# Attention values with 64-column value blocks as weights and transposed probabilities moving

### Which function is being tuned?

```python
m = jnp.maximum(jnp.maximum(s_loc.max(-1, keepdims=True), s_ctx.max(-1, keepdims=True)), sink_l)
p_loc = jnp.exp(s_loc - m)
p_ctx = jnp.exp(s_ctx - m)
denom = p_loc.sum(-1, keepdims=True) + p_ctx.sum(-1, keepdims=True) + jnp.exp(sink_l - m)
o = jnp.einsum('bnhgqk,bnkhd->bnqhgd', p_loc / denom, vw) + jnp.einsum('bnhgqk,bchd->bnqhgd', p_ctx / denom, v_ctx.astype(f32))
```

### What does the change do?

The product with the values is turned around. Before, the transposed probabilities (128x128) were the weights and 64 columns of values moved; the result had queries on the partitions. Now a block of 64 value columns is the weights and the 128 columns of transposed probabilities move; the result has the head's 64 dimensions on the partitions, one head of the pair in each half, and the matmuls of the two heads alternate key tile by key tile. So one call handles a whole pair, in even steps. The output needs no transpose any more; in its place the reciprocal denominators, spread to 64 columns for each head (`rden_b`), are transposed by TensorE, copied from PSUM to SBUF (`rden_t`) and multiplied by VectorE. `probT` has four buffers in place of two. GpSimd takes over the sum of sink and denominator, the shift of the sink (one exponential on ScalarE for a pair in place of two) and the low part `xlo`; its query low parts are spread over the loop. One semaphore replaces the two per-layer ones of the Fourier part.

```diff
@@ -180,8 +180,11 @@
                   for v in range(KV_HEADS)] for b in range(2)]
         vatt = place("vatt", [P, TOK // P, P], f32, zt[0])
         prob = place("prob", [P, 2, 640], f32, t0 + 3072)
-        probT = place("probT", [P, 2, 640], f32, t0 + 3072 + 5120)
-        otok = place("otok", [P, 2, P], f32, t0 + 3072 + 10240)
+        probT = [place(f"probT{b}", [P, 640], f32, at)
+                 for b, at in enumerate((t0 + 3072 + 5120, t0 + 3072 + 7680, zt[2], zt[3]))]
+        rden_b = place("rden_b", [P, 2, P], f32, t0 + 3072 + 10240)
+        rden_t = place("rden_t", [P, 2, P], f32, t0)
+        oatt = [place(f"oatt{b}", [P, P], f32, zt[2 + b] + 2560) for b in range(2)]
 
         wfin = place("wfin", [P, D], f32, x0)
         osb = place("osb", [P, 2, D], f32, x0 + D * 4)
...
@@ -311,7 +314,10 @@
         s_ptc = [sem(f"att_pt_ctx{l}") for l in range(DEPTH)]
         s_av = [sem(f"att_av{l}") for l in range(DEPTH)]
         s_o = [sem(f"att_out{l}") for l in range(DEPTH)]
-        s_oT = [sem(f"att_outT{l}") for l in range(DEPTH)]
+        s_rT = [sem(f"att_rdenT{l}") for l in range(DEPTH)]
+        s_es = sem("att_sink_shifted")
+        s_ee = sem("att_sink_exp")
+        s_rb = sem("att_rden_ready")
         s_dv = sem("dve_chain")
         s_ac = sem("act_chain")
         s_wf = sem("wfin_loaded")
@@ -442,6 +448,14 @@
             return len(att_units(l)) // GROUP
 
 
+
+        def f1_count(l, tt):
+
+            return l * (TOK // P) + tt + 1
+
+        def pair_count(l, pr):
+
+            return sum(len(att_units(a)) // 2 for a in range(l)) + pr + 1
 
         turn_order = [4, 5, 0, 3, 1, 2]
         fwd, bwd = [4, 5, 0, 1, 2, 3], [5, 4, 3, 2, 1, 0]
@@ -626,12 +640,40 @@
                     for half in range(2):
                         low(ak_lo[v][HD * half:HD * half + HD, :], z[own, AK_T, :], ak_hi[v][own, :]
                             ).then_inc(s_kl[l], 1)
-                for t in range(GROUP):
-                    for v in range(KV_HEADS):
-                        own, oth = slice(HD * v, HD * v + HD), slice(HD - HD * v, 2 * HD - HD * v)
-                        st = aq_st[t % 2][v]
-                        pool.wait_ge(s_qh[l], KV_HEADS * t + v + 1)
-                        low(st[oth, 0:tq], z[own, AQ_T + t, 0:tq], st[own, 0:tq]).then_inc(s_ql[l], 1)
+
+                def query_low(t, v):
+
+                    own, oth = slice(HD * v, HD * v + HD), slice(HD - HD * v, 2 * HD - HD * v)
+                    st = aq_st[t % 2][v]
+                    pool.wait_ge(s_qh[l], KV_HEADS * t + v + 1)
+                    low(st[oth, 0:tq], z[own, AQ_T + t, 0:tq], st[own, 0:tq]).then_inc(s_ql[l], 1)
+
+                for v in range(KV_HEADS):
+                    query_low(0, v)
+                pool.wait_ge(s_ql[l], KV_HEADS)
+                units = att_units(l)
+                for pr in range(len(units) // 2 + 2):
+                    if pr < len(units) // 2:
+                        n, t, _ = units[2 * pr]
+                        p = slice(pr % 2 * 2, pr % 2 * 2 + 2)
+                        hd = l * AH + t
+                        pool.wait_ge(s_nm[l], 2 * pr + 2)
+                        nc.gpsimd.tensor_tensor(esink[:, p], negm[:, p], sink[:, hd:hd + GROUP + 1:GROUP], ALU.add
+                                                ).then_inc(s_es, 1)
+                        pool.wait_ge(s_p[l], 2 * pr + 2)
+                        pool.wait_ge(s_ee, pair_count(l, pr))
+                        nc.gpsimd.tensor_tensor(rden[:, p], den[:, p], esink[:, p], ALU.add).then_inc(s_den[l], 1)
+                        at = pr % (pair_units(l) // 2) - 1
+                        if t + 1 < GROUP and 0 <= at < KV_HEADS:
+                            pool.wait_ge(s_den[l], pr + 1)
+                            query_low(t + 1, at)
+                            pool.wait_ge(s_ql[l], KV_HEADS * (t + 1) + at + 1)
+                    if pr >= 2:
+                        out = pr - 2
+                        n, t, _ = units[2 * out]
+                        cols = slice(n * P, (n + 1) * P)
+                        pool.wait_ge(s_yhi[l], 3 + out)
+                        low(xlo[:, 4 + t, cols], oatt[out % 2][:, :], xhi[:, 4 + t, cols]).then_inc(s_y[l], 1)
 
         @blk.tensor
         def _(pe):
...
@@ -935,38 +977,39 @@
                         last = nc.tensor.transpose(pn[:, dst:dst + P], prob[:, q % 2, j * P:(j + 1) * P], ident)
                     last.then_inc(s_pt[l], 1)
 
-                def att_values(q):
-                    n, t, s = units[q]
+                def att_values(pr):
+                    n, t, _ = units[2 * pr]
                     lo, nk = local_keys(n)
-                    if q == 0:
+                    if pr == 0:
 
                         pe.wait_ge(s_y[l], 4)
-                    pe.wait_ge(s_ptc[l], q + 1)
-                    pe.wait_ge(s_ptl[l], q + 1)
-                    if s == 0 and q >= 4:
-
-                        pe.wait_ge(s_y[l], 3 + q // 2)
+                    pe.wait_ge(s_ptc[l], 2 * pr + 2)
+                    pe.wait_ge(s_ptl[l], 2 * pr + 2)
+                    if pr >= 2:
+                        pe.wait_ge(s_o[l], pr - 1)
                     tiles = [lo + j for j in range(nk)] + [4, 5]
                     for j, kt in enumerate(tiles):
-                        last = nc.tensor.matmul(pa[q // 2 % 2][:, s * HD:(s + 1) * HD], probT[:, q % 2, j * P:(j + 1) * P],
-                                                vatt[:, kt, s * HD:(s + 1) * HD],
-                                                start=(j == 0), stop=(j == len(tiles) - 1))
+                        for s in range(KV_HEADS):
+                            own = slice(s * HD, (s + 1) * HD)
+                            last = nc.tensor.matmul(pa[pr % 2][own, 0:P], vatt[:, kt, own],
+                                                    probT[(2 * pr + s) % 4][:, j * P:(j + 1) * P],
+                                                    start=(j == 0), stop=(j == len(tiles) - 1))
                     last.then_inc(s_av[l], 1)
 
-                def att_out(pr):
-                    pe.wait_ge(s_o[l], pr + 1)
-                    nc.tensor.transpose(pa[pr % 2][:, P:2 * P], otok[:, pr % 2], ident).then_inc(s_oT[l], 1)
+                def att_rden(pr):
+                    pe.wait_ge(s_rb, pair_count(l, pr))
+                    nc.tensor.transpose(pa[pr % 2][:, P:2 * P], rden_b[:, pr % 2], ident).then_inc(s_rT[l], 1)
 
                 att_scores(1)
                 for q in range(len(units) + 3):
-                    if q >= 4 and q % 2 == 0:
-                        att_out((q - 4) // 2)
                     if q + 2 < len(units):
                         att_scores(q + 2)
+                    if q >= 3 and q % 2 and q < len(units) + 2:
+                        att_rden((q - 3) // 2)
                     if q < len(units):
                         att_transpose(q)
-                    if 1 <= q <= len(units):
-                        att_values(q - 1)
+                    if q >= 2 and q % 2 == 0 and q <= len(units):
+                        att_values((q - 2) // 2)
 
             for i, (kind, l, m, hf, units, kt) in enumerate(phases):
                 t = tokens(i)
...
@@ -1212,7 +1255,6 @@
                 for q in range(len(units) + 4):
                     if q < len(units):
                         n, t, s = units[q]
-                        hd = l * AH + t + GROUP * s
                         w = (local_keys(n)[1] + 2) * P
                         act.wait_ge(s_nm[l], q + 1)
                         if q >= 2:
@@ -1220,22 +1262,25 @@
                         if q >= 4:
                             act.wait_ge(s_den[l], q // 2 - 1)
                         b = slice(q % 4, q % 4 + 1)
-                        nc.scalar.activation(esink[:, b], sink[:, hd:hd + 1], ACT.Exp, bias=negm[:, b])
                         nc.scalar.activation(prob[:, q % 2, 0:w], pg[q % 2][:, TOK - w:TOK], ACT.Exp,
                                              bias=negm[:, b], accum_out=den[:, b]).then_inc(s_p[l], 1)
+                        if q % 2:
+                            p = slice(q % 4 - 1, q % 4 + 1)
+                            act.wait_ge(s_es, pair_count(l, q // 2))
+                            nc.scalar.activation(esink[:, p], esink[:, p], ACT.Exp).then_inc(s_ee, 1)
                     if 1 <= q <= len(units):
                         nk = local_keys(units[q - 1][0])[1]
                         nb = max(nk, 1)
                         act.wait_ge(s_pt[l], q)
-                        if q >= 3:
-                            act.wait_ge(s_av[l], q - 2)
-                        nc.scalar.copy(probT[:, (q - 1) % 2, nb * P:(nk + 2) * P], pn[:, 512:512 + (nk + 2 - nb) * P]
+                        if q >= 5:
+                            act.wait_ge(s_av[l], (q - 5) // 2 + 1)
+                        nc.scalar.copy(probT[(q - 1) % 4][:, nb * P:(nk + 2) * P], pn[:, 512:512 + (nk + 2 - nb) * P]
```

(50 more changed lines are left out.)

### What did one profiled run look like?

The page is one execution under the profiler, slowest core; times in us unless marked ns, Lnnn a source line. Parts: engine busy times, 40 slices in busy tenths (PEclk is TensorE's granted clock), DMA queues, the critical chain, the costliest instruction groups (busy, mean ns, idle before and its releaser), DMA issues.

```text
span 2779.0 us, 42188 instructions
## 1 busy us (share of the span) xinstructions
PE 2692.2 (97%) x15515; PEld 2331.0 (84%) x15515; DVE 1540.4 (55%) x2701; ACT 697.0 (25%) x1075; POOL 49.1 (2%) x51
## 2 busy tenths in 40 slices
PE   6999999999989999999999999999999989999998
PEld 4888888888879888888888888888887869888886
DVE  5776477543368377626773677257535466533332
ACT  4111111132247231111111311111113245422222
POOL 0000000000021000000000000000000020000000
PEclk9999999999989999999999999999999999999999
DMA  7877477413200167626762577257422300233332
GB/s 223 194 184 182 112 182 186 118 51 83 61 1 2 46 144 186 164 63 163 185 162 60 125 183 172 70 144 185 121 67 72 83 16 7 80 96 106 91 103 86
DMA packets 485789, 316.89 MB, mean 114 GB/s; under 512 B 30588, under 2 KB 483664, under 8 KB 485712
## 3 DMA queue, kind: packets, MB, share of 16 engines
q1 hardware_dynamic: 485712, 315.88, 44.5%
HBM read 313.73 MB, written 2.10 MB: 114 GB/s over the span
## 4 chain that ended last, share of the span: by engine, by line
PE 91%; DVE 4%; ACT 2%; issue 1%; DMA 1%; SPq 1%; DVEq 0%; ACTq 0%
PE pg L647 79%; PE pg L714 4%; PE p L951 2%; PE pn L935 1%; PE p L662 1%; DVE xlo L1480 1%; PE pg L894 1%; DVE tnorm L1472 1%; ACT whi L1043 0%; PE pg L899 0%; DMA ada_first<-in_w_ada 0%; DVE wlo L1332 0%; ACT qd L1148 0%; PE pg L900 0%; ACT xhi L1115 0%
## 5 line engine op out<-in xcount | busy, mean ns | idle before, releaser
L647 PE MATMUL pg<-xhi,whi 128*128 128x512 f32 x2880 | 801.9, 347 | 8.2 <-DVE wlo L1332 6.2
L647 PE MATMUL pg<-xlo,whi 128*128 128x512 f32 x2880 | 797.7, 345 | 0.0
L647 PE MATMUL pg<-xhi,wlo 128*128 128x512 f32 x2880 | 797.0, 345 | 0.0
L1043 ACT CAST whi<-raw 128x1024 fp32r<-128x1024 f32 (+1 forms) x288 | 321.7, 1118 | 1072.6 <-PE pg L647 1065.2
L1332 DVE TENSOR_TENSOR wlo<-raw,whi 128x1024 fp32r<-128x1024 f32 (+1 forms) x288 | 377.6, 1311 | 349.2 <-ACT whi L1043 346.3
L647 PEld LDWEIGHTS pg<-xhi,whi 128*128 128x128 f32 x2880 | 455.5, 188 | 77.8 <-DVE wlo L1332 7.7
L647 PEld LDWEIGHTS pg<-xhi,wlo 128*128 128x128 f32 x2880 | 456.1, 188 | 70.5
L647 PEld LDWEIGHTS pg<-xlo,whi 128*128 128x128 f32 x2880 | 455.6, 188 | 69.5
L1413 DVE SCALAR_TENSOR_TENSOR part<-ada,cond,part 128x256 f32<-128x256 f32 x960 | 465.3, 485 | 32.7
L1521 DVE SCALAR_TENSOR_TENSOR h<-pg,gcol,h 128x512 f32 (+1 forms) x118 | 71.4, 639 | 452.9 <-PE pg L647 452.9
L647 PE MATMUL pg<-ahi,whi 128*128 128x512 f32 x1100 | 305.9, 346 | 0.0
(11 more groups left out here) (202 smaller groups left out, 2017.3 us busy)
## 6 DMA issues: line engine op xcount, KB each, us to landing
ada<-in_w_ada SPq DMA_DIRECT2D x512, 256.0 KB, 4.1
raw<-in_ffn_w_in SPq DMA_DIRECT2D x176, 512.0 KB, 3.9
raw<-in_ffn_w_out SPq DMA_DIRECT2D x64, 704.0 KB, 4.5
raw<-in_w_in SPq DMA_DIRECT2D x24, 512.0 KB, 4.0
ada_first<-in_w_ada SPq DMA_DIRECT2D x8, 1024.0 KB, 12.0
raw<-in_w_in SPq DMA_DIRECT2D x16, 256.0 KB, 3.6
raw<-in_w_o SPq DMA_DIRECT2D x16, 256.0 KB, 2.7
raw<-in_w_o SPq DMA_DIRECT2D x32, 128.0 KB, 2.9
```

Source lines behind the costliest of these rows:

```text
L647: last = nc.tensor.matmul(pg[s][:, p0:p1], w[:, s, k], v[:, k, p0:p1], start=(k == 0 and n == 0), stop=(k == kt - 1 and n == 2))
L1043: nc.scalar.copy(whi[:, s, 0:nk], raw[:, s, 0:nk]).then_inc(s_whi[s], 1)
```

### What were the times without the change?

| what | value |
| --- | --- |
| time, median of 3 runs | 2784.86 us (2778.41 to 2785.48) |
| the profiled execution: its own time, span | 2781.14 us, 2779.0 us |
| TensorE matmul (PE) busy | 2692.2 us, 97% of the span |
| TensorE weight loads (PEld) busy | 2331.0 us, 84% |
| VectorE (DVE) busy | 1540.4 us, 55% |
| ScalarE (ACT) busy | 697.0 us, 25% |
| GpSimd (POOL) busy | 49.1 us, 2% |
| chain that ended last: PE, DVE, ACT | 91%, 4%, 2% |
| chain, line 951 (attention values) and line 935 (probability transposes) | 2% and 1% |

### What was expected?

The prediction took a ring of waits between TensorE and VectorE as the bound: 5.05 us against 4.5 for a wide pair. With 0.4 us lost in 32 wide pairs, 2784.86 + 13 gave about 2797 us, range 2770 to 2816.

### Faster or slower?

New time over old: 1.0195, so slower.

The changed kernel takes 2836.24 us (median; 2829.96 to 2840.82) against 2784.51 us: ratio 1.0195, 95% interval 1.0175 to 1.0214. It is slower by 52 us, four times the loss that was forecast and outside the range.

The account below looks back on a forecast made before the run.

Parts of the forecast that it names:

- the direction: Whole kernel: slower, about 2797 us against 2784.86; chance of slower 0.55.
- the loop: Attention, TensorE and VectorE: scores, transposed reciprocals, copy, multiply, maximum, probability copy, transposes, values wait in turn; 5.05 us a wide pair.
- reciprocal and negation 0.3 us: VectorE, between the maximum and the probability copy: both together take 0.3 us, the forecaster's own estimate.
- the scores, put at 0.6 us: TensorE's first term once around: the scores of a unit take 0.6 us.
- with 2 key tiles no loss: Attention pairs with 2 key tiles: no loss expected, against about 0.3 us more with 4 tiles.
- the 13 us of the forecast: Attention of both layers: 32 wide pairs lose 0.4 us each, 13 us in all.
- Term in the kernel's favour: TensorE's values: twenty instructions for a pair take 1.6 us in place of 2.1, because the partition halves overlap.
- The other side's argument: Ring has slack, TensorE stays the limit: 640 value instructions save about 30 ns each, 19 us, giving 2766 us; faster 0.2.

### Why the forecast had the right mechanism and the wrong size

**Main cause.** The change made each pair of attention units a serial loop between TensorE and VectorE and put new VectorE work on it: a 942 ns reciprocal of 128 columns between the row maximum and the probability copy, and a wait, a copy and a multiply ahead of the maximum. TensorE, busy for 94% of the first attention stage before, is busy for 71% of it after. Moving the reciprocal behind the probability copy, with all of its 0.94 us, brought the time from 2836.24 to 2800.88 us although VectorE's busy time in attention rose by 3 us; moving the output's copy and multiply half a pair later brought 2801.66; a short reciprocal (of the two distinct values of a row, then spread by a copy) and the late output together brought 2787.56, 1.0015 of the kernel before (1.0003 to 1.0026). So it is the place of the work and not its amount that costs. An estimated 10 us or so of each of these savings are TensorE's clock, which came back with every edit (below).

**Right: the direction and the loop.** The forecast said that VectorE would wait in odd steps for reciprocals which TensorE transposes only after the next scores, and that the next transposes would wait for the probability copy behind the maximum. The chain of waits shows that loop, link by link, at 5.62 us from one transpose of the reciprocals to the next, with the values of four key tiles and the transposes of five, where the forecast's terms add up to 5.05; a pair of the kernel before took about 4.5.

**Wrong step: "reciprocal and negation 0.3 us".** That term was estimated from nothing that the profile of before shows at this width. The only reciprocal there had 2 columns and took 156 ns; this one has 128 and took 942, or (942 - 155) / 126 = 6.2 ns for each further column. With the negation the chain gives it 0.90 us, three times the term. The Trainium skill, "VectorE: DVE Perf Modes", section "First, the fixed hardware budget", says that Reciprocal is an iterative divide with a repeat count of 8; the trace fits that, since a copy with the same 128 columns, from the same spread input, took 0.23 us against 0.94. Replaced by a 2-column reciprocal and a spreading copy, it gave back 0.43 us a pair where both kernels ran at the full clock (5.76 to 5.33 us with five key tiles), and 28 us in all, the clock's part included. A second term was short too: the scores, put at 0.6 us, about what a unit of four key tiles took before; the loop above holds those of a unit of five, 1.01 us.

**Wrong step: with 2 key tiles no loss.** Such a pair took 2.5 to 2.9 us before (from one output transpose to the next). It takes 4.12 us after, at the full clock, between these two transposes of the reciprocals in the first layer:

```profile
910.28 0.27 PE L1001 MATMUL p<-consts,rden_b 128*128 128x128 f32 x1
914.40 0.27 PE L1001 MATMUL p<-consts,rden_b 128*128 128x128 f32 x1
```

Its tiles are short, but reciprocal, copy, multiply and the steps between the engines are as long as in a pair with four or five, so it loses no less: 1.2 us or more, where a pair of five key tiles lost 1.2 (4.56 to 5.76 us).

**Missed: the clock.** In the first layer the granted clock of TensorE fell from 0.97 to 0.84 of 2.4 GHz; stretches of it, such as 870 to 880 us, ran at 1.2 GHz (0.50). TensorE had idled in every pair before that, but in the second layer it idled as much (busy for 70%, against 71%) and kept 0.97, so why the clock fell in the one layer stays open. It wasn't the cause of the slowdown, since the second layer lost 18.5 us at 0.97 against 0.98, but it added to it: a pair with 2 key tiles took 4.12 us at a granted clock of 1.00 and 5.51 at 0.50 (875.97 to 881.48 us). An estimate of its share: each of the four edited kernels (reciprocal late; reciprocal short; output late; short and late together) saved 0.52 to 1.08 us a pair in the second layer; 24 pairs at the same rate leave 10 to 11 us of the first layer's saving unexplained in all four, and all four have the clock back at 0.96 or 0.97. That fits the savings of the short reciprocal and of the late output, 28 and 35 us alone, which come to 49 and not 62 together: each of them alone already brings the clock back. The estimate takes it that pairs with 2 key tiles save as much as those with four or five. At a granted clock of 1.00 they do: with the reciprocal behind the probability copy the one went from 4.12 to 3.47 us, and a pair of five key tiles from 5.76 to 5.12.

**Added up,** as an estimate: the 13 us of the forecast; 24 more because the 32 pairs with four or five key tiles lost 1.16 us each (18.5 us over the 16 of the second layer) and not 0.4; 10 from the 8 pairs with 2 key tiles, at 1.2; 10 to 11 from the clock. That is 57 to 58 us, and the attention of the two layers grew by 58 us in the profiled executions.

**Term in the kernel's favour, too small.** Twenty value instructions were put at 1.6 us; they take 1.24, 62 ns each against 106 with 128-column weights. The Trainium skill, "TensorEngine Tiling (Array Packing)", section "Key Properties", says that different tiles can load weights and multiply in parallel; the pace fits this, but no run parts the two halves from the narrower weights: in the kernel before, 16 instructions with 64-column weights and 64 moving columns, eight in a row into one half, started within 0.93 us, 58 ns each (783.53 to 784.46 us). The cheaper values still win nothing: with the short reciprocal and the late output TensorE idles for 29 of the 184 us of attention, and the time is that of before within 0.3%.

**The other side's argument** (TensorE stays the limit, 2766 us) was wrong in its condition: TensorE wasn't the limit any more once its transposes, and the values of both units behind them, waited in every pair for VectorE's copy of the probabilities (1.50 us of idle time ahead of the transposes at 856.06 us). Whether the gain would show if the values of a pair were also put later, so that they have slack behind that copy, wasn't tried.

### What carries over to other kernels?

Before work is moved to another engine, follow each result around to the next use of the same engine; if the path closes, its sum is the new period, however idle each engine is. An instruction that feeds only a later step belongs behind the one that another engine waits for: moving one instruction on VectorE behind two others was worth 35 us here, about 10 of them through the clock. Take a reciprocal of the few distinct values and spread the result, not the reverse.

### What did the runs show of the hardware?

- VectorE's float32 reciprocal took 942 ns for 128 columns and 155 ns for 2; a copy of 128 columns from SBUF took 0.23 us, and from PSUM 0.29 us.
- Float32 matmuls with 64-column weights and 128 moving columns, in turns into the two partition halves, start every 62 to 64 ns; with 128-column weights and 64 moving columns they start every 106 ns. Whether the weights' width or the halves make the difference, no run shows.
- The low part of a 128x128 tile took GpSimd 0.46 us where VectorE took 0.29; the output projection starts 1.85 us after the last matmul in place of 0.96, about 0.9 us more in each layer. That wait now holds VectorE's copy and multiply too.
- A pair with 2 key tiles took 4.12 us at a granted clock of 1.00 and 5.51 us at 0.50.
